# Branch c's attention loop on TensorE, regrouped into steps of two items

**Profiler page.** The page is one execution under the profiler, slowest core; times in us unless marked ns, Lnnn a source line. Parts: engine busy times, 40 slices in busy tenths (PEclk is TensorE's granted clock), DMA queues, the critical chain, the costliest instruction groups (busy, mean ns, idle before and its releaser), DMA issues.

```text
span 4202.1 us, 52029 instructions
## 1 busy us (share of the span) xinstructions
PE 3970.4 (94%) x17600; PEld 2863.1 (68%) x17600; DVE 2291.2 (55%) x4421; ACT 1442.9 (34%) x3096; POOL 2209.0 (53%) x2881
## 2 busy tenths in 40 slices
PE   9999988888789999989999999999999999999998
PEld 7877633333336666679867768888888867768887
DVE  8376887887866766555375434321331375434321
ACT  3142322222245444455243323322332143323322
POOL 7646633333333333348835637556665735637654
PEclk9999999899999999999999999999999999999999
DMA  5342799999999999955412313333333312313332
GB/s 149 88 112 71 316 427 427 427 427 427 421 426 421 415 419 423 425 214 178 128 40 71 91 49 102 99 93 99 95 98 94 99 41 71 96 46 105 95 95 75
DMA packets 190865, 839.69 MB, mean 200 GB/s; under 512 B 41744, under 2 KB 44480, under 8 KB 125120
## 3 DMA queue, kind: packets, MB, share of 16 engines
q0 software_dynamic: 73728, 536.90, 30.4%
q1 hardware_dynamic: 91904, 293.46, 22.2%
q10 hardware_dynamic: 25024, 6.69, 0.8%
HBM read 831.47 MB, written 4.59 MB: 199 GB/s over the span
## 4 chain that ended last, share of the span: by engine, by line
PE 70%; DMA 14%; DVE 9%; issue 2%; ACT 2%; POOL 1%; DVEq 1%; ACTq 0%; POOLq 0%; SPq 0%
PE bank L954 17%; PE bank L956 17%; PE bank L955 17%; PE bank L1353 7%; DMA rows_o<-in_peer_uv,of_picks_int 5%; DMA rows_x<-in_peer_uv,of_picks_int 4%; DVE rows_o L2802 1%; PE bank L1048 1%; DMA row_temps<-in_peer_uv,of_picks_int 1%; POOL wl L781 1%; DMA rows_w<-in_peer_uv,of_picks_int 1%; DMA work<-in_peer_uv,of_picks_int 1%; DVE rows_x L2802 1%; DVE rows_w L2802 1%; PE bank L1386 1%
## 5 line engine op out<-in xcount | busy, mean ns | idle before, releaser
L781 POOL TENSOR_TENSOR wl<-raw,wh 128x256 fp32r<-128x256 f32 (+1 forms) x1024 | 824.9, 835 | 246.4 <-ACT wh L2062 221.6
L954 PE MATMUL bank<-xh,wh 128*128 128x512 f32 (+1 forms) x2304 | 881.4, 383 | 3.3 <-POOL wl L781 3.3
L956 PE MATMUL bank<-xh,wl 128*128 128x512 f32 (+1 forms) x2304 | 862.9, 375 | 0.0
L955 PE MATMUL bank<-xl,wh 128*128 128x512 f32 (+1 forms) x2304 | 862.2, 374 | 0.0
L781 POOL TENSOR_TENSOR wl<-raw_more,wh 128x256 fp32r<-128x256 f32 (+1 forms) x812 | 628.0, 804 | 300.3 <-ACT wh L2062 289.7
L954 PEld LDWEIGHTS bank<-xh,wh 128*128 128x128 f32 x2304 | 434.4, 189 | 106.1 <-issue 28.3
L956 PEld LDWEIGHTS bank<-xh,wl 128*128 128x128 f32 x2304 | 434.2, 188 | 79.2
L955 PEld LDWEIGHTS bank<-xl,wh 128*128 128x128 f32 x2304 | 434.8, 189 | 74.3 <-issue 2.2
L1353 PE MATMUL bank<-rows_o,diag 128*128 128x512 f32 x676 | 326.9, 618 | 47.7 <-ACT diag L2018 46.8
L2860 DVE TENSOR_TENSOR work<-bank,rstd 128x512 f32<-128x512 f32 (+1 forms) x184 | 114.9, 627 | 458.0 <-PE bank L956 457.0
L2009 ACT ACTIVATE of_picks<-of_picks 128x1 f32<-128x1 f32 (+1 forms) x302 | 61.2, 203 | 744.4 <-DVE rows_o L2802 257.4
(11 more groups left out here) (585 smaller groups left out, 7991.5 us busy)
## 6 DMA issues: line engine op xcount, KB each, us to landing
raw_more<-in_w_l SPq DMA_DIRECT2D x186, 512.0 KB
raw<-in_w_l SPq DMA_DIRECT2D x182, 512.0 KB
raw<-in_w SPq DMA_DIRECT2D x54, 512.0 KB
raw_more<-in_w_l SPq DMA_DIRECT2D x40, 448.0 KB
raw<-in_w_l SPq DMA_DIRECT2D x40, 448.0 KB
raw_more<-in_w_l SPq DMA_DIRECT2D x28, 256.0 KB
raw<-in_w_l SPq DMA_DIRECT2D x28, 256.0 KB
raw<-in_w SPq DMA_DIRECT2D x20, 256.0 KB
```

Of the source, the lines that this page charges most:

```text
L781: last = gp.tensor_tensor(wl[:, slot, c], source[:, c], f32(wh[:, slot, c]), ALU.subtract)
L954: pe.matmul(out, wh[:, slot, c], ah, start=k == 0, stop=False)
L955: pe.matmul(out, wh[:, slot, c], al, start=False, stop=False)
L956: mm = pe.matmul(out, wl[:, slot, c], ah, start=False, stop=k == last)
```

**Old kernel.**

| what | before |
| --- | --- |
| time, median of 3 runs (lowest to highest) | 4204.0 us (4202.61 to 4206.78) |
| the profiled execution's own time / its span | 4203.93 us / 4202.1 us |
| TensorE (PE) busy over the span | 3970.4 us, 94% |
| VectorE (DVE) / ScalarE (ACT) / GpSimd (POOL) busy | 55% / 34% / 53% |
| mean granted TensorE clock | 0.982 |
| branch c's loop in layer 0 | 2414.04 us to about 2500 us |
| of it, window 2414.04 to 2500.00: PE / DVE / ACT busy | 85.18 / 29.13 / 27.20 us, granted clock 1.00 |
| window 2422.90 to 2432.30, one pair of items | 9.40 us, PE busy 9.40 us |
| PE's waits from 2413.8 to 2500 us | one, 0.8 us, on ScalarE's copy of a turn |

**Reference program.**

```python
scale = (C_NOPE_DIM + C_ROPE_DIM) ** -0.5
sc = (jnp.einsum('bqhd,bkhd->bhqk', qn, k_nope) + jnp.einsum('bqhd,bkd->bhqk', qp, k_pe)).astype(jnp.float32) * scale
p = jax.nn.softmax(sc, axis=-1).astype(v.dtype)
o = jnp.einsum('bhqk,bkhd->bqhd', p, v)
...
gates = jax.nn.sigmoid(h @ w_gate[l] + b_gate[l]).reshape(b, s_len, N_BRANCH, D_MODEL)
x = x + jnp.sum(gates * proj, axis=2) @ w_out[l]
```

**Modification.** TensorE's loop takes 10 steps in place of 18. Step t turns item 2t-2, computes the scores of items 2t and 2t+1, multiplies by the values where a head is complete (steps 4, 5, 8 and 9), turns item 2t-1, and then computes one whole chunk of the gate's linear. Before, a step had one half chunk and then one turn, with the scores of a pair ahead of every second half chunk. The programs of the other engines are untouched.

```diff
@@ -1572,30 +1572,40 @@
 
                 pe.wait_ge(op_ready.sem, op_ready.at(use.next("op", 3), l))
                 t_base = use["turn"]
-                for s in range(18):
-                    if s < 16 and s % 2 == 0:
-                        h, qb = item_c(s)
-                        if s > 1:
-
-                            pe.wait_ge(exp_ready.sem, exp_ready.at(48 + s, l))
+
+                def turn_c(i):
+
+                    pe.wait_ge(prob_ready.sem, prob_ready.at(48 + i + 1, l))
+                    turn_tile(work[:, i % 4, :], l)
+
+                def values_c(h, turns):
+
+                    wait_total(l)
+                    pe.wait_ge(turn_read.sem, turn_read.at(t_base + turns, l))
+                    for b in range(NB):
+                        mm = pe.matmul(total[:], vt[:, b, h * P:(h + 1) * P], pt_c[h % 2][:, b, :], start=b == 0, stop=b == NB - 1)
+                    mm.then_inc(summed.sem, 1)
+
+                for t in range(10):
+                    if 1 <= t <= 8:
+                        turn_c(2 * t - 2)
+                    if t < 8:
+                        h, qb = item_c(2 * t)
+                        if t > 0:
+
+                            pe.wait_ge(exp_ready.sem, exp_ready.at(48 + 2 * t, l))
                         for m in range(2):
                             pe.matmul(score[m][:], qk[:, h + m, qb * P:(qb + 1) * P], qk[:, 6 + h + m, :], start=True, stop=False)
                         for m in range(2):
                             r = 64 * m
                             pe.matmul(score[m][:], qk[r:r + 64, 4 + h // 2, qb * P:(qb + 1) * P], qk[r:r + 64, 10, :],
                                       start=False, stop=True).then_inc(scored.sem, 1)
-                    if s < 16:
-                        linear(AT_L["gate_c"], s // 2, l, normed, share=(s % 2, 2))
-                    if s >= 8 and s % 8 < 2:
-                        h = 2 * (s // 8 - 1) + s % 8
-                        wait_total(l)
-                        pe.wait_ge(turn_read.sem, turn_read.at(t_base + s - 1, l))
-                        for b in range(NB):
-                            mm = pe.matmul(total[:], vt[:, b, h * P:(h + 1) * P], pt_c[h % 2][:, b, :], start=b == 0, stop=b == NB - 1)
-                        mm.then_inc(summed.sem, 1)
-                    if 1 <= s <= 16:
-                        pe.wait_ge(prob_ready.sem, prob_ready.at(48 + s, l))
-                        turn_tile(work[:, (s - 1) % 4, :], l)
+                    if t in (4, 5, 8, 9):
+                        values_c(2 * (t // 4 - 1) + t % 4, 2 * t - 1 if t % 4 == 0 else 2 * t - 2)
+                    if 1 <= t <= 8:
+                        turn_c(2 * t - 1)
+                    if t < 8:
+                        linear(AT_L["gate_c"], t, l, normed)
                 t0 = use["total"] - 4
                 for j in range(8):
                     linear(AT_L["br_c"], j, l, pair(oh, ol), (total_read, t0))
```

**Forecast.** TensorE was taken to bound branch c. New waits of 8.5 and 3.1 us less 1.0 us saved gave 10.6 us a layer, 21 us in two layers: 4225 us, range 4217 to 4231.

**After the run.** Slower: a run takes 0.64% more time than it did.

| what | before | after |
| --- | --- | --- |
| time, median of 6 runs each, the two kernels side by side | 4203.31 us | 4229.88 us (4224.89 to 4233.41) |
| ratio to before, 95% interval | | 1.0064 (1.0053 to 1.0075) |
| the profiled execution's own time / its span | 4203.93 / 4202.1 us | 4224.89 / 4223.1 us |
| branch c's loop, layer 0: first scores to first matmul of `br_c` | 2414.04 to 2504.73: 90.69 us | 2410.84 to 2514.16: 103.32 us |
| the same, layer 1 | 3671.69 to 3762.38: 90.69 us | 3681.25 to 3783.17: 101.92 us |

The changed kernel is slower by 0.64%, 26.6 us by the medians. One of the six runs before took 4946.45 us; the ratio leaves it out, and the median of the other five is 4202.61 us. In the two profiled executions the two loops account for 12.63 + 11.23 = 23.86 us.

A forecast was written before the change was run, and what follows sets the result against it.

The forecast's parts named there:

- TensorE has no slack here: Branch c: TensorE is busy nearly without a gap, so a microsecond taken or a new wait goes straight into the end.
- Five waits a layer of about 1.7 us: Branch c, steps 1, 2, 3, 6, 7: TensorE idles before item 2t-1's turn, awaiting VectorE's maximum and normalising; 8.5 us a layer.
- No wait in step 4: Branch c, step 4: the values, 3.59 us, cover VectorE's maximum and normalising before the turn.
- one of about 3.1 us in step 5: Branch c, step 5: head_out waits for the values, then maximum and normalising follow; about 3.1 us idle after the values.
- The loop's last two steps: Branch c's tail, steps 8 and 9: keeps the order it had; no new wait counted.
- The saving of 1.0 us a layer: Branch c: one turn-to-linear entry less in each of 8 steps, plus about 0.02 to 0.05 us of smaller effects.
- The sum of 10.6 us a layer: Branch c's loop: 8.5 + 3.1 - 1.0 = 10.6 us a layer lost, 21 us in two layers.
- The other side named: Branch c: item 2t-1 is normalised before its turn, only saved entries remain, 4202 us; chance of within 0.2%: 0.05.

**Why the prediction was right.**

The main cause of the measured 26.6 us (4203.31 to 4229.88 us, ratio 1.0064, 1.0053 to 1.0075) is a wait of TensorE for VectorE in branch c's loop: 12 waits, 22.4 us in the profile, six in each layer. An item is one head and one block of 128 queries, its turn is the transposing of its four tiles, and step t of TensorE's new loop computes the scores of items 2t and 2t+1. The change put the turn of item 2t-1 right behind the scores of items 2t and 2t+1, while VectorE's program, which was left as it was, takes the maximum of item 2t (from those very scores) before it normalises item 2t-1. With only these two operations exchanged in VectorE's program, and the changed program on TensorE, the five waits of 1.64 us in each layer were gone and the kernel took 4206.8 us beside 4202.7 us of the kernel before. With the second head's `head_out` (VectorE's splitting of the finished values) moved behind the normalising as well, no new wait was left: 4200.4 us, the same as before within the interval. The other way round, with VectorE's program left alone and only this turn put back between the halves of the linear, the kernel took 4203.3 us.

Point by point:

- That TensorE has no slack here, so that a wait goes into the end in full: right. PE was busy 88.80 of the loop's 90.69 us before; the loops grew by 12.63 and 11.23 us, and the stretch behind the last loop took 0.2 us more, so nothing was given back later.
- Five waits a layer of about 1.7 us, in steps 1, 2, 3, 6 and 7: they came in these steps, with 1.64 us each. The length was read from the kernel before: TensorE's scores ended at 2425.79 us, VectorE started the maximum at 2425.89 and ended its normalising at 2427.45. The same 1.56 us stood there all along, covered by half a linear.
- No wait in step 4, where the values stand before the turn, and one of about 3.1 us in step 5, where `head_out` waits for those values first: none, and 3.01 us. (The parts named for the 3.1 us, two operations of 0.69 us and the 1.56 us, add to 2.94 us only.) With `head_out` alone moved behind the normalising that wait vanished, the loops became 4.66 and 3.22 us shorter, and the kernel took 4218.1 us. With the normalising first and `head_out` still before it, 2.18 us were left.
- The loop's last two steps keep their order and cost nothing new: right, the two waits there were 0.78 and 1.11 us before and 0.78 and 1.12 us after.
- The saving of 1.0 us a layer from fewer changes of kind between matmuls: too high. Without any new wait the loop took 90.07 instead of 90.69 us, 0.6 us less. The prediction took 8 steps at 0.09 us for one entry and 0.02 to 0.05 us of smaller effects, for which it gave no row. Five steps became about 0.10 us shorter each (9.38 to 9.28 us from turn to turn), steps 4 and 5 only 0.09 us together, and step 0, which has no turn, 0.01 us. The prediction counted the entry into the linear that goes, but not that the turn now comes after the scores, where it and the change into the linear take 0.41 us instead of 0.35, and that the values behind the scores take 3.54 us instead of 3.43.
- The sum of 10.6 us a layer: layer 1 lost 11.23 us, layer 0 12.63 us. In layer 1 the five waits cost 8.6 us beside the kernel without any new wait (8.5 in the sum), the one of step 5 3.3 us (3.1 in the sum), and the saving was 0.6 us (1.0 in the sum). A wait costs more than its idle time, since matmuls overlap: the second half of the scores has a row of 1.13 us, but without a wait the turn starts 1.06 us after the start of that row, and with the wait of 1.64 us it started 2.77 us after it, 1.71 us later. The step took 10.99 us with the wait and 9.28 us without. The prediction did not name this; that its five waits fit is the luck of having rounded 1.66 us up to 1.7. What it had no term for is the clock: in layer 0 it fell after the 3.01 us, which cost another 1.4 us.
- The other side named, that the normalising would be done in time and the kernel end at 4202 us, did not come; it is what the kernel with both of VectorE's orders changed does.

The time, 4229.9 us, lay above the 4225 us forecast, inside the range. 2.7 of the 4.9 us between them are the loops' 23.9 us against the 21.2 us of the sum. The remaining 2.2 us are not found in any wait, and their cause is open. The interval of the ratio, 22 to 32 us, holds the 23.9 us of the loops; the six runs themselves spread from 4224.89 to 4233.41 us, and the one profiled was the fastest. TensorE's clock may have a part in it, which is not shown: two of the other five runs had a mean granted clock of 0.979 and took 4229.66 and 4230.77 us, while the profiled one had 0.982, and no run of the four kernels of the experiments or of the kernel before beside them had less than 0.981. The slowest run, 4233.41 us, had 0.981, so the clock does not order the six.

**What to carry to other kernels.**

When work is moved on one engine, read the order of the programs of the engines that feed it. An operation that is "one item behind" may stand, in the other engine's program, after something that needs the work just issued; then moving its consumer closer puts the feeder's whole work between two operations of the first engine, which stands idle for it. The length of the new wait could be read here before any run, to within 0.1 us: take from the timeline when the feeding engine finishes today, counted from the event that releases it, and compare it with what will stand between in the new order (here 1.56 us of VectorE's work against nothing, 3.5 us of values, or half a linear of 2.85 us). And price the gain the same way: here it was 0.6 us a layer, too little to measure in 4200 us, even when all waits were taken away.

**What was not expected of the hardware.**

TensorE's clock. In layer 0 of the changed kernel the engine stood idle for 3.01 us in step 5 after 61 us at full clock with waits of no more than 1.64 us, and then showed half the clock, the 1.2 GHz level. In layer 1 the same wait of 3.01 us, after the same work, left the clock at full. Windows of the changed kernel, of the loop in layer 0 from its first linear to the end of the wait, of the first microseconds after it, of what followed, and of the same step in layer 1 (length in us, busy us and number of instructions of PE, of its weight loads, of DVE, ACT and POOL, then granted clock, DMA share, GB/s):

```profile
2413.70:2475.07 61.37, 53.44 (x214) 33.91 (x212) 19.92 (x51) 16.05 (x35) 21.28 (x37) 1.00 0.13 37
2475.07:2476.50 1.43, 1.43 (x6) 1.33 (x7) 1.35 (x4) 0.40 (x3) 0.00 (x0) 0.50 0.06 17
2475.07:2478.50 3.43, 3.43 (x11) 2.91 (x12) 1.85 (x5) 2.00 (x6) 0.00 (x0) 0.56 0.02 7
...
2478.50:2514.20 35.70, 30.52 (x124) 19.52 (x122) 9.26 (x23) 8.43 (x17) 6.89 (x15) 1.00 0.08 22
...
3745.47:3751.45 5.98, 5.98 (x28) 4.95 (x29) 1.85 (x5) 2.00 (x6) 0.00 (x0) 1.00 0.01 3
```

From turn to turn, step 5's second turn and its linear took 2482.45 - 2475.07 = 7.38 us in layer 0 and 5.98 us in layer 1: the 1.4 us that layer 0 lost more than layer 1. Where the wait was 2.18 us the same stretch took 5.96 us, at full clock, in the one profile of that kernel; where there was none, the clock over both loops was 1.00. The Trainium skill, page "TensorE: Matmul & The Clock Gate", Part 1, describes a gate that gives an idle engine half the clock, and says that the window in which the chip watches the engine runs freely, so that the point at which the clock rises depends on where in it the first matmul lands. The page says this of the rise. Here the clock fell after one of two equal waits, which would fit the same rule; no run here shows such a window. Whether the clock fell in this place in the five executions that were not profiled cannot be said.

A smaller thing: what a change of kind costs depends on the pair. From its start to the linear's next matmul, a turn after the linear took 0.35 us, and the same turn after the scores 0.41 us (2424.40 - 2423.99, with VectorE normalising first).
